# A two-layer backbone: layer 0's last expert is added on chip in a second residual pass, and a split sum in layer 1's last experts

## The edit

In layer 0, expert 31's results are no longer stored. The gathers wait for expert 30's store, land in `slotA`, and slots that lie in expert 31's block get index 0 and weight 0. Expert 31's weighted one-hot (`late_rows`) is transposed by TensorE while SiLU runs, and a matmul of `yS[1]` with it, for 4 pairs of channel chunks, gives its share for all 512 tokens, which VectorE adds to `xT` by itself. The branch for extra blocks now stands between experts 30 and 31. The square root reads the sums straight from PSUM with epsilon as bias, its table is loaded earlier, and the last tile is squared in two halves. In layer 1's last four experts the first half of `add_expert` stands ahead of the wait for SiLU. The region of the DRAM table that is filled at the start is one block larger, in 8 pieces in place of 5.

```diff
-        yg = [cut(mix, 2 * D * i, 2, D) for i in range(NTILE)]
-        fw = [mix[:, 8192 + D * i:8192 + D * (i + 1)] for i in range(2)]
+        yg = [cut(slotA, 2 * D * i, 2, D) for i in range(NTILE)]
+        late_rows = cut(mix, 6656, NTILE, 2 * BLK)
+        late_spread = mix[:, 7168:7680]
...
-        SPARE = 5
+        LATE_STEPS = ("r0", "a0", "a1", "r1", "a2", "a3", "r2", "r3a", "r3b")
+        SPARE = 8
...  # SyncE
-                    sp.wait_ge(*since(mo_y[l], E))
-                    store(sp, E - 1, yS[1], mo_st[l][1])
...  # TensorE, in expert(j, s, last)
+                    if not last:
+                        wait_alone(pe, *since(mo_oh[l], e + 2))
+                        moe_rows(l, 1 - s, mo_xs[l])
+                    else:
+                        pe.wait_ge(*since(mo_oh[l], E + 1))
+                        for i in range(NTILE):
+                            ins = tr(bank[5][:, P * i:P * i + P], late_rows[:, i, :])
+                        ins.then_inc(mo_xs[l].sem, 1)
...
+                expert(E // 2 - 1, 0)
                 with pe.If(n > 0):
+                    pe.wait_ge(*since(mo_y[l], E - 1))
...
                 pe.sem_inc(xt_end, 1)
+                expert(E // 2 - 1, 1, True)
...  # TensorE, layer 1
+                        else:
+                            wait_alone(pe, *since(mo_y[l], e))
+                            add_expert(1 - s, chunks_=(0, 1))
                         wait_alone(pe, *since(mo_a[l], e + 1))
                         moe_turn(s, mo_aT[l])
...
+                        elif last and q == 1:
+                            add_expert(1 - s, chunks_=(2, 3))
...  # TensorE, combine
+                def add_last(i):
+                    for half in range(2):
+                        r = slice(64 * half, 64 * half + 64)
+                        last = mm(bank[2 * (i % 2) + half], yS[1][r, P * i:P * i + P], late_spread[r, :])
+                    last.then_inc(cb_T[l].sem, 1)
...
+                turn(0)
+                pe.wait_ge(*since(mo_xk[l], E + 1))
+                pe.wait_ge(*since(mo_y[l], E))
+                add_last(0)
+                add_last(1)
+                turn(1)
+                pe.wait_ge(*since(cb_r[l], late_no["a0"]))
+                add_last(2)
+                pe.wait_ge(*since(cb_r[l], late_no["a1"]))
+                add_last(3)
+                turn(2)
+                pe.wait_ge(*since(cb_r[l], late_no["r1"]))
+                turn(3)
+                for i in range(NTILE):
                     sums(i)
...  # ScalarE
+            def root_of_sum(o, i):
+                done(fn(o, i, ACT.Sqrt, bias=const("eps")), rms_out)
...
                 for i, t in enumerate(TILES[l]):
+                    act.wait_ge(cb_g[t], 32)
+                    done(fn(yg[i][:, 0, :], yg[i][:, 0, :], ACT.Copy, scale=early_wt[:, 0, i:i + 1]), cb_s[l].sem)
+                fn(nbias, rst[:, 0:2], ACT.Sqrt)
...  # VectorE
+                def add_last(i, turned):
+                    dve.wait_ge(*since(cb_T[l], turned))
+                    for half in range(2):
+                        c = 4 * half + i
+                        for w in range(2):
+                            x = xT[:, c, 256 * w:256 * w + 256]
+                            y = bank[2 * (i % 2) + half][:, 256 * w:256 * w + 256]
+                            last = V.scalar_tensor_tensor(x, y, modT[:, l, 5 * KC + c, w:w + 1], x, ALU.mult, ALU.add)
...
+                weigh(0)
+                results(E // 2 - 1, 1)
+                residual2(0, 1)
+                weigh(1)
+                add_last(0, 2)
+                add_last(1, 3)
+                weigh(2)
+                residual2(1, 4)
+                add_last(2, 5)
+                weigh(3)
+                add_last(3, 6)
+                residual2(2, 7)
+                residual2(3, 8)
+                inverse(trs[:, 0:P * (NTILE - 1)], NTILE - 1)
+                inverse(trs[:, P * (NTILE - 1):T])
...  # GpSimd
                 for s in range(2):
-                    pool.wait_ge(*since(mo_st[l][s], 16 + 16 * E))
+                    pool.wait_ge(*since(mo_st[l][s], 16 + 16 * E - 32 * s))
```

More of the change, by code:

```diff
@@ L54 @@
 NBLK = [E + n for n in XBLK]
-MISC_W = 1396
+MISC_W = 1412
 STEPS = T // BLK - 1
@@ L76 @@
     ("ident", P), ("ones", P), ("tri_f", P), ("tri_b", P), ("tri_x", P), ("mask_f", P), ("mask_b", P), ("rot", P),
-    ("cos", LAT), ("sin", LAT), ("sel", 16), ("iota", BLK), ("thr", STEPS), ("slots", NBLK[1])])
+    ("cos", LAT), ("sin", LAT), ("sel", 16), ("iota", BLK), ("thr", STEPS), ("slots", NBLK[1]), ("eps", 1)])
 def constants():
@@ L110, in constants @@
     put("thr", BLK * (1 + np.arange(STEPS))[None, :])
+    put("eps", EPS)
     put("slots", BLK * np.arange(NBLK[1])[None, :] + np.arange(P)[:, None] % BLK)
@@ L290, in build @@
         misc_wt = small_tile(2 * NTILE)
+        early_wt = small_tile(2, NTILE)
+        late_wt = small_tile(2, NTILE)
         psum = stack.enter_context(nc.psum_tensor("psum", [P, 8 * 512], F32))
@@ L335, in build @@
         ro["owc"] = [mix[0:1, 5120:5120 + XBLK[l] * E].rearrange("p (a e) -> p a e", e=E) for l in range(L)]
-        SPARE = 5
+        LATE_STEPS = ("r0", "a0", "a1", "r1", "a2", "a3", "r2", "r3a", "r3b")
+        late_no = {k: i + 1 for i, k in enumerate(LATE_STEPS)}
+        SPARE = 8
         NU = NTILE * H
@@ L387, in build @@
         n1_sq = counted("n1_squares", KC)
-        f_sq = [Entry(n1_sq[0].sem, KC + NTILE)]
+        f_sq = [Entry(n1_sq[0].sem, KC + NTILE + 1)]
         n1_ac = counted("n1_accumulated", KC - 1)
@@ L470, in build @@
         h2_row = counted("h2_row", NTILE)
-        mo_oh = counted("mo_onehot", E)
-        mo_xs = counted("mo_rows", E)
-        mo_xk = counted("mo_rows_copied", E)
+        mo_oh = counted("mo_onehot", E + 1)
+        mo_xs = counted("mo_rows", E + 1)
+        mo_xk = counted("mo_rows_copied", E + 1)
         mo_xT = counted("mo_xT", E)
@@ L494, in build @@
         cb_w = counted("cb_weighted", NTILE)
-        cb_T = counted("cb_transposed", NTILE)
-        cb_r = counted("residual2", NTILE)
+        cb_T = counted("cb_transposed", 2 * NTILE)
+        cb_r = counted("residual2", len(LATE_STEPS))
         mo_st = by_buffer("mo_stored", 16 + 32 * (E // 2))
@@ L1034, in moe @@
                 moe_x(mo_xT[l])
-                def pair(j, last):
-                    for s in range(2):
[L1039 to L1054, removed]
@@ L1055, in moe, with expert @@
-                with pe.Fori(0, E // 2 - 1) as j:
-                    pair(j, False)
-                pair(E // 2 - 1, True)
+                def expert(j, s, last=False):
+                    e = 2 * j + s
+                    w = (slotA, slotB)[s]
+                    pe.wait_ge(gu_full[s], 32 * j + 32)
+                    wait_alone(pe, *since(mo_xc[l], e + 1))
+                    moe_gate_up(s, w, mo_gu[l])
+                    if not last:
[6 more added lines that the diff above has]
+                        ins.then_inc(mo_xs[l].sem, 1)
+                    wait_alone(pe, *since(mo_a[l], e + 1))
+                    moe_turn(s, mo_aT[l])
+                    if not last:
+                        wait_alone(pe, *since(mo_xk[l], e + 2))
+                        moe_x(mo_xT[l])
+                    pe.wait_ge(dn_full[s], 16 * j + 16)
+                    wait_alone(pe, *since(mo_ac[l], e + 1))
+                    moe_down(s, w, mo_d[l])
@@ L1058, in moe @@
+                with pe.Fori(0, E // 2 - 1) as j:
+                    for s in range(2):
+                        expert(j, s)
                 pe.wait_ge(*since(ro_done[l], 1))
                 n = pe.value_load(ownI[0:1, XBLK[l]:XBLK[l] + 1], min_val=0, max_val=XBLK[l])
-                pe.wait_ge(*since(mo_y[l], E - 1))
+                expert(E // 2 - 1, 0)
                 with pe.If(n > 0):
+                    pe.wait_ge(*since(mo_y[l], E - 1))
                     with pe.Fori(0, n) as b:
@@ L1093, in gate_up4, with add_expert @@
                     last.then_inc(done_.sem, 1)
-            def add_expert(s, first=False, last=False, done_=None):
-                for i in range(4):
+            def add_expert(s, first=False, last=False, done_=None, chunks_=range(4)):
+                for i in chunks_:
                     for half in range(2):
@@ L1200, in combine, with turn @@
             def combine(l):
-                n = len(TILES[l])
-                sq, summed = n1_sq[1], n1_mm[1].sem
+                def turn(i):
+                    pe.wait_ge(*since(cb_w[l], i + 1))
+                    for k in range(KC):
+                        o = 512 * (6 - 2 * (i % 2)) + P * k
+                        last = tr(psum[:, o:o + P], yg[i][:, 0, P * k:P * k + P])
+                    last.then_inc(cb_T[l].sem, 1)
[3 more added lines that the diff above has]
+                        last = mm(bank[2 * (i % 2) + half], yS[1][r, P * i:P * i + P], late_spread[r, :])
+                    last.then_inc(cb_T[l].sem, 1)
                 def sums(i):
```

(140 more changed lines are left out.)

## The computation

```python
for l in range(2):                         # 256 context + 256 latent tokens, 1024 channels, float32
    h = modulate(rmsnorm(x, g_norm1[l]), ...)      # same for the context tokens in layer 0
    x = x + mod[:, 2] * mixers(h)                  # attention, spatial gate, mLSTM, merged
    h = modulate(rmsnorm(x, g_norm2[l]), ...)
    eid, wt = hier_route(h, ...)                   # 2 of 32 experts for each token
    x = x + mod[:, 5] * moe_experts(h, eid, wt, w_gate[l], w_up[l], w_down[l])
out = rmsnorm(x, g_final)                  # latent tokens; layer 1's experts see only these
# an expert: (silu(xb @ w_gate[e]) * (xb @ w_up[e])) @ w_down[e]; 1024 -> 512 -> 1024
```

## Baseline

| what | value |
|---|---|
| time, median of 3 runs | 2163.74 us |
| the profiled execution: its own time | 2166.03 us |
| the profiled execution: its span | 2164.3 us |
| TensorE busy | 2017.9 us (93%) |
| VectorE / ScalarE busy | 747.5 us (35%) / 409.8 us (19%) |
| DMA, mean over the span | 258 GB/s |
| TensorE busy from 1200.6 to 1244.2 us | 15.2 us of 43.6 us |
| granted clock from 1205 to 1214 us / from 1214 to 1235 us | 0.50 / 0.70 |
| first gather issued to first weighting of tile 0 on ScalarE | 1205.03 to 1211.54 us |
| one weighting of a tile, ScalarE / VectorE | 1.15 us / 1.28 us |
| one expert, gate and up: TensorE | 7.04 us |
| TensorE waits for SiLU and product, last expert of layer 1 | 1.51 us |

### One profiled run, no edit

How to read it: one execution, slowest core, us unless ns; L and a number is a source line. 1 busy time by engine, 2 the same in 40 slices (tenths; PEclk the granted TensorE clock), 3 DMA queues, 4 the chain that set the end, 5 groups by cost and what they waited for, 6 DMA issues and landing times.

```text
span 2164.3 us, 23561 instructions
## 1 busy us (share of the span) xinstructions
PE 2017.9 (93%) x9082; PEld 1078.3 (50%) x9082; DVE 747.5 (35%) x1689; ACT 409.8 (19%) x833; POOL 44.9 (2%) x66
## 2 busy tenths in 40 slices
PE   5999999999998999999999499999888999999997
PEld 2466444566445333333333348787777444444443
DVE  2895223375323311111111487234543311121113
ACT  3111223332001111111111221233301111011001
POOL 1110000000000000000000210000000000000000
PEclk8999999999998999999999799999899999999999
DMA  9863111110353699999998374331055799999995
GB/s 383 301 247 122 61 68 49 38 40 30 140 213 128 273 428 428 429 428 429 429 427 369 128 274 175 117 117 59 35 217 216 306 427 428 427 429 428 428 427 212
DMA packets 59919, 557.85 MB, mean 258 GB/s; under 512 B 6720, under 2 KB 6720, under 8 KB 25664
## 3 DMA queue, kind: packets, MB, share of 16 engines
q1 hardware_dynamic: 46384, 502.49, 56.5%
q0 software_dynamic: 13456, 54.28, 6.9%
HBM read 543.37 MB, written 13.39 MB: 257 GB/s over the span
## 4 chain that ended last, share of the span: by engine, by line
PE 87%; DVE 5%; DMA 3%; ACT 3%; issue 1%; POOL 0%; SPq 0%; ACTq 0%; DVEq 0%; POOLq 0%
PE psum L672 84%; PE psum L675 2%; ACT mix L1348 1%; DMA slotB<-wmod_dram 1%; DMA ring<-wbr_dram 1%; ACT slotA L1348 1%; DMA slotA<-crow_dram 1%; ACT slotB L1348 0%; DVE slotA L1867 0%; DMA mix<-y_rows,slotI 0%; DVE xT L2353 0%; DVE slotA L1895 0%; DVE slotA L1726 0%; DVE slotA L1785 0%; DVE mix L1788 0%
## 5 line engine op out<-in xcount | busy, mean ns | idle before, releaser
L672 PE MATMUL psum<-hT,ring 128*128 128x512 f32 (+1 forms) x1664 | 586.1, 509 | 10.4 <-ACT hT L1348 9.0
L672 PEld LDWEIGHTS psum<-hT,ring 128*128 128x128 f32 x1664 | 315.1, 193 | 245.1 <-issue 222.7
L1348 ACT ACTIVATE mix<-psum 128x256 f32<-128x256 f32 (+2 forms) x224 | 113.4, 521 | 919.7 <-PE psum L672 895.6
L672 PE MATMUL psum<-slotA,mix 128*64 128x512 f32 x1024 | 229.5, 595 | 0.8 <-ACT mix L1348 0.8
L672 PE MATMUL psum<-slotB,mix 128*64 128x512 f32 x1024 | 229.5, 595 | 0.5 <-issue 0.5
L2202 DVE CUSTOM_DVE_ANT_0 slotB<-slotB,slotA 128x1024 f32<-128x1024 f32 x160 | 183.7, 1220 | 26.0 <-ACT slotA L1348 25.8
L2180 DVE TENSOR_TENSOR mix<-mix,psum 64x512 f32<-64x512 f32 x64 | 44.3, 692 | 425.6 <-ACT mix L1348 425.6
L672 PEld LDWEIGHTS psum<-slotA,mix 128*64 128x64 f32 x1024 | 71.0, 137 | 136.3 <-issue 136.3
L672 PEld LDWEIGHTS psum<-slotB,mix 128*64 128x64 f32 x1024 | 70.9, 137 | 136.2 <-issue 136.2
L672 PE MATMUL psum<-mix,ring 128*128 128x512 f32 (+1 forms) x384 | 128.6, 494 | 9.0 <-DMA ring<-wbr_dram 5.0
L672 PE MATMUL psum<-hT,mix 128*64 128x512 f32 x512 | 116.0, 595 | 0.0
(11 more groups left out here) (225 smaller groups left out, 1644.5 us busy)
## 6 DMA issues: line engine op xcount, KB each, us to landing
slotA<-w_gate_dram SPq DMA_DIRECT2D x32, 2048.0 KB, 9.8
slotA<-w_up_dram SPq DMA_DIRECT2D x32, 2048.0 KB, 14.2
slotA<-w_down_dram SPq DMA_DIRECT2D x32, 2048.0 KB, 11.1
slotB<-w_gate_dram SPq DMA_DIRECT2D x32, 2048.0 KB, 9.8
slotB<-w_up_dram SPq DMA_DIRECT2D x32, 2048.0 KB, 14.2
slotB<-w_down_dram SPq DMA_DIRECT2D x32, 2048.0 KB, 11.8
ring<-win_dram SPq DMA_DIRECT2D x52, 1024.0 KB, 4.8
slotB<-wmod_t_dram POOLq DMA_DIRECT2D x40, 1024.0 KB, 7.3
```

The lines of the kernel that those rows point to most:

```text
L672: return nc.tensor.matmul(o, a, b, start=start, stop=stop)
L1348: return nc.scalar.activation(o, i, f, bias=bias, scale=scale, accum_out=accum)
```

## On the chip

The kernel now needs 0.56% less time.

The changed kernel takes 2153.58 us (median of 5 runs, 2150.07 to 2154.68), the kernel before 2163.74 us (median of 5, 2163.07 to 2170.83). The ratio is 0.9944, 95% interval 0.9933 to 0.9955: 12 us less by the ratio, 10.2 us by the medians. Forecast were 2144.4 us and a range of 2140 to 2151, so the direction came and the size did not: 19.3 us less were forecast.

The account below looks back on a forecast made before the run. Between the layers a chain, not an engine, was held to bound the kernel. Terms: 2163.7 - 15.8 (layer 1's earlier start) - 4 (add_expert) - 0.5 (final norm) + 1 (branch, fill) = 2144.4 us, range 2140 to 2151.

Parts of the forecast that it names:

- The gathers' start: Layer 0's end: gathers start from expert 30's copy, near 1192.1 us instead of 1205.03, with tile 0 there at 1198.6.
- The queue of VectorE: Behind expert 31: copy, four residual tiles, three weightings, sixteen adds (6.5 us); residual ends near 1221.6 us, before 1234.1.
- The way to the other side: Between layers: VectorE's nine steps each wait 2 us for half-clock TensorE, branch costs several us; 2169 us, slower: 0.03.
- What follows the last add: Before layer 1: table load, copies through VectorE and one whole tile's square leave the path; about 4.7 us, not 8.1.
- The sum in layer 1's last experts: Layer 1, four experts: half of add_expert, 1.0 of 2.0 us, moves into a 1.51 us wait; 4 us less.
- The final norm: Final norm: loses VectorE's pass over the sums, 0.42 us, and its handover; 0.5 us less.
- The branch between two experts: TensorE, between experts 30 and 31: the branch can no longer hide; 1 us more, together with the larger fill.

## Afterwards

### Why the prediction was right in its direction and wrong in its size

The main cause of the measured gain is what was forecast: the gathers run under layer 0's last expert. The stretch from the copy of that expert's results to layer 1's first matmul went from 43.7 to 31.5 us. With the gathers alone held back until the expert's last matmul the stretch from that matmul to layer 1's first was 42.2 us in place of 31.6, and the kernel took 2163.32 us against 2165.61 before: of the 12 us by the ratio, 9.5 were gone.

In the traces the span shrank by 11.3 us, where the terms of the forecast add up to 19.3. Of the 8.0 us between, 3.4 were missing at layer 1's start (12.4 us earlier, forecast 15.8), 4.0 in the stretch from layer 1's expert 28 to the end (0.5 us less, forecast 4.5), and 1.6 in between, where nothing was forecast; the 1 us set against the change did not come.

**The gathers' start, right.** The gathers were to follow the copy of expert 30's results and begin at 1192.1 us, with tile 0 there at 1198.6; they began at 1191.20, and its weighting at 1197.71.

**The queue of VectorE, right.** Behind expert 31's last matmul the new pass was held to be bound by VectorE's own work, one copy, four residual tiles, three weightings and sixteen adds, with the last add done at 1221.6 us; it ended at 1221.05. The way to the other side that the forecast named, a pass held up by TensorE at half clock, had the clock right and the place wrong: it cost nothing in the pass and came behind it.

**What follows the last add, too small: 4.7 us forecast, 8.75 measured.** This is the first failed term. The forecast took the 8.1 us that stood between the last add and layer 1's first VectorE product before, and subtracted what the change removes. So it left TensorE's sums of squares where they had stood, half of them ahead of the last add. But the on-chip add writes pairs of channel chunks for all 512 tokens, so no tile is final, and none can be squared, until the last of these adds at 1216.57 us. All 64 matmuls of the sums fall behind it. And TensorE, idle for 4.21 us just before, had fallen from its 2.4 GHz level (granted clock 1.00) to its 1.2 GHz level (0.50) until about 1222 us, so they took 9.77 us. With TensorE kept busy by four matmuls that nobody reads, the clock stayed at 1.00, the sums took 7.52 us, and layer 1 started 29.3 us after the copy: 2.2 of the 4.05 us missed are the clock. The remaining 1.8 us I put down to the bunching of squares, sums and roots behind the last adds; no run took that apart. The Trainium skill, "TensorE: Matmul & The Clock Gate", Part 1, says of the low level that it is the default and "activity releases the throttle"; the trace agrees, with 0.68 and 0.50 in and behind the idle stretch, and 1.00 from 1200 to 1228 us where it was filled.

**The sum in layer 1's last experts, wrong: 4 us forecast, 0.1 to 0.9 measured.** This is the second failed term. In four experts half of a matmul group that adds an earlier expert's rows was moved into TensorE's wait for SiLU. From expert 28 to the end the kernel took 0.5 us less than before, of which 0.4 are the final norm's; against the kernel with this split undone it took 0.9 us less. The wait for SiLU did shrink, from 1.51 to 0.44 us in each of the four, and where weights were no limit an expert's step shrank by 0.86 us (13.31 against 14.17), not the 1.0 assumed. But the step was not free to shrink. An expert's 6.29 MB at the 427 to 429 GB/s that the profile shows flat over layer 1's experts take 14.7 us, more than TensorE's 14.55 in the loop and its 14.17 in the last four, and the landing of a w_up load had grown from 13.3 to 19.9 us by the last expert, 0.7 us before its use. The forecast looked at TensorE's waits, and before the change no matmul waited for a load there. The time saved turned into 0.42, 1.15 and 1.15 us of waiting for weights. With the split undone the kernel took 2154.68 us, not distinguishable from 2153.58; with a sixth less weights to load, it took 2149.97 us with the split and 2153.52 without: 3.55 us, and 3.4 in the traces. The Trainium skill, "DMA: Bandwidth & Descriptors", subsection "Where 436 GB/s comes from", puts the limit of the 16 ports at 435 GB/s; the trace's 428 lies just under it.

**The final norm, right: 0.5 us forecast, 0.4 measured.** Its root reads the sums straight from PSUM, without VectorE's pass over them. With the lighter loads and no split, where the steps were 14.17 us as before, expert 28 to the end took 73.55 us against 73.96 before.

**The branch between two experts, wrong: 1 us forecast with the larger fill, none measured.** The branch for extra blocks now stands between layer 0's last two experts, and the fill of the DRAM table at the start is larger. From expert 30's first matmul to expert 31's it is 15.30 us before and after, and the copy of expert 31's results comes 0.2 us earlier than before.

**What stays open.** From layer 1's first matmul to its expert 28 the kernel took 1.6 us more than before. The first load of branch weights went out 292.0 us after that matmul before and 292.5 after, which makes 0.45 us of it. This goes with the clock at layer 1's start: in the four traces whose granted clock was 0.50 over the first 3.8 us the load came 0.4 to 0.7 us late, in the other four, with 0.55 to 0.61, it did not. No run changed that clock alone, so a cause is not shown. The other 1.1 us come later, most of them where branch and output weights stream in. In the four variants with the same instructions and loads in the whole of that part it took between 844.4 and 849.8 us, 846.1 before and 847.7 after, so one trace can't put these down to the change.

### What to carry to other kernels

Before a wait is filled in a loop that streams weights, compare bytes for each step at the flat rate of the DMA row with the step's time, and read the time from issue to landing of the last loads, not their median: where it has grown to the distance between issue and use, a shorter step is given back as a wait for data. When a load is moved under the work ahead of it, sum the queue that is left from rows, as here, where the sum came within 0.6 us; but list also what the new order postpones, as here every square behind the last add, and what an idle TensorE costs the matmuls that follow.

### What the runs showed of the hardware that was not expected

A filler matmul of 128x512 in float32 with 128 columns of weights took 0.90 us at full clock, in two records of 0.45; the ones with 64 columns of weights, issued in pairs to two halves of a bank, took 0.22 us a record on average.

The landing time of the weight loads grew by about 0.14 us an expert, the gap between 14.69 and 14.55 us, and in single steps of more than that: from 15.2 to 16.9 us for a w_up load of the kernel before near 1830 us. Nothing in the profile names the cause of such a step, and repeated runs of every kernel here are 3 to 8 us apart.

A wait for weights can cost more than itself. In the kernel with the gathers held back TensorE waited 2.54 us for the last w_up load; the granted clock was then 0.59 from 2130.4 to 2134.0 us, and the 32 matmul records behind the wait took 8.78 us in place of 7.04. Behind the waits of 1.15 us in the changed kernel they took 7.09.
